# Two of six weight requests per expert pass move from SyncE's queue to ScalarE's own

**Trace summary.** How to read it: one execution, slowest core, us unless ns; L and a number is a source line. 1 busy time by engine, 2 the same in 40 slices (tenths; PEclk the granted TensorE clock), 3 DMA queues, 4 the chain that set the end, 5 groups by cost and what they waited for, 6 DMA issues and landing times.

```text
span 1859.1 us, 24380 instructions
## 1 busy us (share of the span) xinstructions
PE 1687.6 (91%) x10088; PEld 1089.2 (59%) x10088; DVE 744.6 (40%) x931; ACT 506.8 (27%) x701; POOL 83.3 (4%) x91
## 2 busy tenths in 40 slices
PE   7999999999999999989888888888888888888797
PEld 7998899899999998653223222222222222232385
DVE  4456665555454575532212222221222222122464
ACT  5443433444444334441010010001001000110453
POOL 0000000000010130010000000000000000000000
PEclk9999999999999999999999999998999999999999
DMA  7443443444445465559999999999999999999941
GB/s 289 179 182 145 158 156 140 181 163 155 177 187 193 174 238 194 232 207 427 426 426 425 427 425 428 427 426 426 425 427 425 428 427 425 427 424 428 410 163 63
DMA packets 49133, 561.76 MB, mean 302 GB/s; under 512 B 4656, under 2 KB 4656, under 8 KB 6320
## 3 DMA queue, kind: packets, MB, share of 16 engines
q1 hardware_dynamic: 49072, 560.86, 74.2%
HBM read 556.64 MB, written 4.19 MB: 302 GB/s over the span
## 4 chain that ended last, share of the span: by engine, by line
PE 50%; DMA 46%; DVE 2%; ACT 1%; issue 1%; SPq 0%; DVEq 0%; ACTq 0%
DMA ring<-in_w_gate 44%; PE acc L1241 12%; PE acc L1243 12%; PE acc L1242 12%; PE acc L1460 4%; PE big L1241 2%; PE big L1243 2%; PE big L1293 2%; PE big L1242 2%; DMA ring<-in_halves 1%; PE big L1449 1%; PE big L1206 1%; PE mid L1233 0%; DMA xtok<-in_x 0%; PE mid L1266 0%
## 5 line engine op out<-in xcount | busy, mean ns | idle before, releaser
L799 DVE TENSOR_TENSOR bite_lo<-ring,bite_hi 128x1024 fp32r<-128x1024 f32 x272 | 342.5, 1280 | 233.9 <-ACT bite_hi L489 233.2
L489 ACT ACTIVATE bite_hi<-ring 128x1024 fp32r<-128x1024 f32 x272 | 286.6, 1058 | 393.1 <-PE acc L1243 363.6
L1477 PE MATMUL big<-xslot,arena 128*32 128x512 f32 x1024 | 251.1, 664 | 56.7 <-DMA xslot<-in_w_down 55.5
L1241 PE MATMUL acc<-hT_hi,bite_hi 128*128 128x256 f32 x1024 | 293.8, 287 | 1.9 <-ACT arena L557 0.8
L1243 PE MATMUL acc<-hT_lo,bite_hi 128*128 128x256 f32 x1024 | 289.7, 283 | 0.0
L1242 PE MATMUL acc<-hT_hi,bite_lo 128*128 128x256 f32 x1024 | 289.7, 283 | 0.0
L1133 DVE TENSOR_TENSOR xtok<-xtok,big 128x512 f32<-128x512 f32 x256 | 175.7, 688 | 188.9 <-PE big L1498 188.9
L1498 PE MATMUL big<-work,hT_all 128*128 128x512 f32 x512 | 236.9, 605 | 1.2 <-ACT work L683 1.2
L1460 PE MATMUL acc<-ring,arena 128*32 128x512 f32 x1536 | 185.9, 598 | 37.9 <-DMA ring<-in_w_gate 36.5
L1241 PEld LDWEIGHTS acc<-hT_hi,bite_hi 128*128 128x128 f32 x1024 | 196.4, 192 | 4.3 <-issue 4.2
L1242 PEld LDWEIGHTS acc<-hT_hi,bite_lo 128*128 128x128 f32 x1024 | 196.4, 192 | 1.6 <-issue 1.4
(11 more groups left out here) (251 smaller groups left out, 1650.1 us busy)
## 6 DMA issues: line engine op xcount, KB each, us to landing
ring<-in_halves SPq DMA_DIRECT2D x68, 2048.0 KB, 7.8
ring<-in_w_gate SPq DMA_DIRECT2D x64, 2048.0 KB, 26.8
xslot<-in_w_down SPq DMA_DIRECT2D x64, 2048.0 KB, 25.6
ring<-in_w_up SPq DMA_DIRECT2D x32, 2048.0 KB, 26.3
xslot<-in_w_up SPq DMA_DIRECT2D x32, 2048.0 KB, 27.5
xtok<-in_x SPq DMA_DIRECT2D x4, 1024.0 KB, 8.4
arena<-in_ple_proj SPq DMA_DIRECT2D x1, 2048.0 KB, 12.4
projected<-arena SPq DMA_DIRECT2D x8, 256.0 KB, 3.2
```

What stands on the lines that cost most here:

```text
L489: nc.scalar.activation(bite_hi[:, BITE * buf:BITE * (buf + 1)], ring[slot][:, BITE * quarter:BITE * (quarter + 1)], ACT.Copy)\
L799: tt(bite_lo[:, at], ring[slot][:, BITE * quarter:BITE * (quarter + 1)], bite_hi[:, at].bitcast(F32), ALU.subtract).then_inc(lo_ready, 1)
L1241: mm(dst, x_hi, y_hi, start=start, stop=False, skip_group_check=beside)
L1477: ins = mm(big[rows, 512 * n:512 * (n + 1)], hid[:, c, :], xslot[i][:, at:at + 512], start=c < TILES, stop=c >= FC - TILES)
```

**Timings so far.**

- median of three runs: 1863.5 us
- profiled execution, its own time: 1860.9 us
- its span: 1859.1 us
- PE busy: 1687.6 us (91%)
- ACT busy: 506.8 us (27%)
- packets on the one DMA queue (q1): 49072, 560.86 MB
- chain that ended last: PE 50%; DMA 46%; DVE 2%; ACT 1%; issue 1%
- of it, DMA ring<-in_w_gate: 44%

**Reference program.**

```python
D_MODEL, SEQ, D_EXPERT, N_EXPERTS = 2048, 256, 512, 32
...
    # experts: w_gate/w_up (E, D, F), w_down (E, F, D)
    def expert_block(args):
        xr, e = args
        return (jax.nn.silu(xr @ w_gate[e]) * (xr @ w_up[e])) @ w_down[e]

    yb = lax.map(expert_block, (xb, block_expert)).reshape(m_pad, D)
    y = jnp.zeros((N, D), f32).at[tok_pad].add(yb.astype(f32) * w_pad[:, None])
```

**Change tried.** From the second pass on, SyncE requests only slots 0 to 3. ScalarE reads the expert's number itself at the start of each pass of its loop, waits for slots 4 and 5, and requests both down halves on its own queue before its work on the pass. The transfers, their sizes, the slots and the semaphores are the same.

```diff
             with sp.Fori(1, passes) as n:
                 e = sp.value_load(tab[0:1, bass.ds(n + EXPERT_OF, 1)], min_val=0, max_val=EXPERTS - 1)
-                for i in range(XRING):
+                for i in range(4):
                     sp.wait_ge(slot_used[i], n)
                     load_expert(e, i)
...
+            def load_down(e, i):
+
+                src = down_v[i % 2][bass.ds(e, 1)].rearrange("e p c d -> (e p) c d")
+                nc.scalar.dma_start(xslot[i].rearrange("p (c d) -> p c d", c=2), src).then_inc(raw_in[i], 16)
+
             expert(0)
             act.wait_ge(s["tab_ready"], 1)
             passes = act.value_load(tab[0:1, PASSES:PASSES + 1], min_val=EXPERTS, max_val=MAX_PASSES)
             with act.Fori(1, passes) as m:
+                e = act.value_load(tab[0:1, bass.ds(m + EXPERT_OF, 1)], min_val=0, max_val=EXPERTS - 1)
+                for i in range(4, XRING):
+                    act.wait_ge(slot_used[i], m)
+                    load_down(e, i)
                 expert(m)
```

**Estimate beforehand.** The prediction took the expert loop to be bound by transfers, with passes staying at 29.5 us, and added a one-time 5.7 us for landing order: 1863.5 + 5.7 = 1869 us, range 1860 to 1885.

**Outcome.** New time over old: 1.0631, so slower.

The changed kernel takes 1981.21 us (median of 4 runs, 1972.54 to 1986.74) against 1863.12 us before: ratio 1.0631, 95% interval 1.059 to 1.0671. The difference is 118 us. The forecast was 1869 us, in 1860 to 1885.

The account below looks back on a forecast made before the run.

Parts of the forecast that it names:

- The loop is bound by bytes, 29.5 us per pass: Expert loop: transfers at 426 GB/s bound it, 4.92 us per slot, 29.5 us per six-slot pass, before and after the change.
- ScalarE asks about 2 us after TensorE ends the old halves, soon enough: Down-half requests in each pass: two copies (1.08 us), table read and issue, about 2 us; ScalarE has idle time enough.
- The two queues share by bytes: Both queues in the expert loop: down halves land 9.8 and 19.7 us after the request, ahead of use; pass stays 29.5 us.
- worse case: Expert loop: shares by row, down halves get a third, land after 28 us; pass 33.4 us, kernel about 1985; no own chance.
- The slow case: Expert loop: half-long down rows get a third, landing after 28 us; pass 33.4 us, kernel about 1985; no own chance.
- The order costs 5.7 us once: Before the last pass can end: about 1.9 slots landed ahead instead of 0.75; 1.15 slots cost 5.7 us, not given back.
- Two queues keep the engines fuller, the way to the other side: Expert loop: 0.2 us less in each of 31 passes, order costing nothing, kernel 1857 us; faster given 0.12.

**Why the prediction was wrong.**

**The main cause.** The engines serve two queues by rows, not by bytes. In a stretch of 17 us with work on both, SyncE's queue moved 328 packets with 4.85 MB and ScalarE's 323 packets with 2.52 MB, because a row of the down halves is 8 KB (8,192 bytes) and a row of the others 16 KB. So the second down half landed some 26 us after its request, TensorE stood about 5 us for it in each pass, and the next request could only leave after it. A pass took 33.0 us on the mean and not 29.5, and the first pass with two queues 40.6 us and not 23.8. With the down rows made 16 KB long, and only the columns of the fold reordered to match, the two-queue kernel took 1865.45 us; with 4 KB rows, and the down matmuls reordered to match, it took 2113.84 us; with the 8 KB rows of the change it took 1981.21 us. Bytes, queue and requesting engine are the same in all three.

The Trainium skill, "DMA: Bandwidth & Descriptors", section "Queues, rings and completion order", says that each DMA engine goes round-robin between the queues that have work and changes only at packet boundaries, a packet being several descriptors. The trace agrees that turns are counted and not weighed: 328 and 323 packets with 8 KB rows, 278 and 268 with 16 KB rows, 544 and 543 with 4 KB rows, in stretches of 17 to 24 us. How many rows a turn has, no run here shows. In "Issuing engines are not separate DMA queues" the same page of the Trainium skill says that a second issuing engine only saves its sequencer time; here, the rate with 16 KB rows was 429 GB/s on two queues and 428 on one.

Step by step:

- **The loop is bound by bytes, 29.5 us per pass: right for the kernel before** (29.5 us measured; the waits of TensorE that it read as 1 to 2 us are 0.55 to 1.45 us in its own rows), and it still held for the two-queue kernel with 16 KB rows (DMA share 1.01 at 429 GB/s). It did not hold after the change: 381 GB/s, and a stretch at the end of a pass in which nothing was left to move (DMA share 0.30 over 3 us).
- **ScalarE asks about 2 us after TensorE ends the old halves, soon enough: the time was even shorter, the "soon enough" did not hold.** The requests left 1.0 us after the end. But both waited for the second half to be used, and with that half late each pass began its requests late: asking for the first of the two halves as soon as its slot is free, before the copies, brought the kernel with the 8 KB rows to 1883.63 us.
- **The two queues share by bytes, so the down halves land 9.8 and 19.7 us after the request, ahead of their use: the step that failed.** It was assumed. Measured were 12.1 and 25.7 us at the median, the second one behind its use. The row lengths that speak against it can be read off the source, and the forecast itself named them, in its worse case. With 16 KB rows the bytes were shared equally (4.13 against 4.03 MB in 19 us), and even then the halves landed after 13.8 and 23.1 us; where the extra 3 to 4 us come from was not isolated.
- **The slow case, in which shares go by row, the down halves get a third of the bytes and the kernel takes about 1985 us: the mechanism was right and the time near (1981), its inner numbers were not.** It put the landing at 28 us, for which it gives no working (a third of 426 GB/s makes 29.5 us for two halves), and the pass at 33.4 us, which leaves 5.4 us for the last matmuls, the copies and the request. Measured were 25.7 us to the landing, as ScalarE's queue has the engines nearly to itself at first (265 packets against 128 in the ten us from 1206 on), and 7.3 us for the rest. Two errors of opposite sign gave 33.0 us, which is luck. The case stood as a rival, and the range of 1860 to 1885 left it out.
- **What that case did not have: the clock.** Around the wait for the second down half the granted clock fell from 1.00 to 0.50, 2.4 to 1.2 GHz, and the matmuls behind it delayed the next request. With five matmuls whose result nobody reads put into the wait, the kernel took 1932.32 us, so the clock's part is about 49 of the 118 us. The Trainium skill, "TensorE: Matmul & The Clock Gate", Part 1, says that a gate sets the clock by how busy the array has lately been; the 0.50 behind a stand of 5.6 us agrees. A low clock cost time only where it held up a request that the loop waited for: with 16 KB rows it fell to 0.50 as well, behind a wait of 4.34 us, while the engines stayed full, and that kernel took 1865.45 us.
- **The order costs 5.7 us once: the mechanism is in line with the runs, the size about right.** At 16 KB rows two queues took 6.8 us more than one (1865.45 against 1858.63), with full engines in both. The loss falls in the first pass with two queues, 32.6 us against 23.8. The forecast had the second up half land 16.5 us after the request for the down halves; in one pass with 16 KB rows TensorE, which had waited for it, took it up after 17.3 us. With the 8 KB rows the same first pass took 40.6 us.
- **Two queues keep the engines fuller, the way to the other side: not seen.** 429 against 428 GB/s at equal rows of 16 KB.

The 118 us can be told apart as estimates, as differences between kernels, so that they need not add up exactly. In the two profiled executions the first pass with two queues accounts for 17 us and the 30 later ones for 104 us (3.5 us each). With TensorE kept busy in the wait the later ones took 31.2 us in place of 33.0, so about half of their loss is the clock and the other half, 1.7 us each, the late landing itself. Of the 17 us in the first pass, 9 us were there with equal rows too. The clock's part is rather a lower bound: in the first pass the clock was still low (0.88), and where TensorE did not wait behind the five matmuls, two of ten passes, they may have held up a half that had landed.

**What to carry to other kernels.**

Before a transfer moves to a second queue, compare the row lengths of the two: with both queues full, a queue here got bytes in proportion to the length of its rows (4, 8 and 16 KB against 16 KB), and the one with short rows got less than its part. Give both the same row length, or let the queue with short rows never run empty by asking for each buffer as soon as that one is free. Where the transfers already filled the engines in one queue, a second queue brought nothing and changed the order in which they land; ask which landing then comes last before its use, whether the next request waits for that use, and what TensorE's clock does behind the wait. Look at the first pass of a loop by itself: here it lost 17 us, five times what a later one lost.

**What was not expected of the hardware.**

- Nearly equal counts of packets at all three row lengths of ScalarE's queue: 268 against 278 at 16 KB, 323 against 328 at 8 KB, 543 against 544 at 4 KB.
- The price of the clock in a closed loop: ten matmul records (two to a matmul) took 4.48 us behind a wait of 5.63 us, and 2.34 us where TensorE had been kept busy. 49 us of the kernel hang on it. With 16 KB rows 16 records took 3.64 us behind a wait of 4.34 us, and it cost nothing.
- Longer rows on the single queue made the kernel 4.5 us faster (1858.63 us, 0.9979) with the same bytes: 428 against 426 GB/s.
- Tiles of TensorE: 16 matmul records of 128x512 on tiles of 32 columns took 1.94 us when they went over four such tiles and 3.63 us over two, at the full clock.
